# Meta keys of a head pair packed into one transpose and one block-diagonal product, in the last attention layer

## The diff under test

For one head pair, two query tiles and two heads give four groups of 16 meta probabilities. Before, each was turned by a transpose of its own (16 columns of output rows) into partitions 0 to 15, and each head had a product of its own with its 16 meta values. Now GpSimd packs the four groups into one tile of 64 columns (`meta_pack_pool`), one transpose turns them, ScalarE copies the two query tiles' blocks to their places, and one product with a block-diagonal tile of values serves both heads. To build that tile, GpSimd writes the 16 meta columns of a value chunk four times side by side (`meta_spread_pool`), TensorE turns these 64 columns, and ScalarE stores them in two halves, each scaled by a column of zeros and ones (`meta_half`). GpSimd's order: spreads 0 to 4, the masking of decays for pairs 0 and 1, spread 5, and then pack and masking by turns.

```diff
+        def meta_spread_pool(pool, v):
+            slot = (FOX_V[v] if v in FOX_V else v + VTURN["fv"]) % 4
+            pool.wait_ge(evac, (BSTART["fkq"] + FOX_V[v] if v in FOX_V else BSTART["fv"] + v) + 1)
+            if v >= 2:
+                pool.wait_ge(v_turned, TFIRST["fv"] + v - 1)
+            pool.tensor_copy(y_meta[:, v % 2, :].rearrange("p (r n) -> p r n", n=META),
+                             yb[:, slot, 0:META].unsqueeze(1).broadcast_to([P, 4, META])).then_inc(v_spread, 1)
+        def meta_turn_pe(pe, dst, v):
+            pe.wait_ge(v_spread, v + 1)
+            pe.transpose(dst[0:META4, 256:384], y_meta[:, v % 2, :], const("ident"))
+        def meta_store_act(act, v, src):
+            for b in range(2):
+                c = V0 + v * 384 + 256 + 64 * b
+                act.activation(scr[0:META4, c:c + 64], src[0:META4, 256 + 64 * b:320 + 64 * b], ACT.Copy,
+                               scale=meta_half[0:META4, b:b + 1]).then_inc(v_meta, 1)
+            act.wait_ge(v_meta, 2 * v + 2)
+        def meta_pack_pool(pool, a, s):
+            pool.wait_ge(p_norm, 2 * (a.head0 + 2 * s + 2))
+            if s > 0:
+                pool.wait_ge(pt_ready, a.head0 + 2 * s)
+            pool.tensor_copy(p_meta[:, :].rearrange("p (t h n) -> p t h n", t=2, h=2),
+                             prob[:, :, 0:2 * a.w0].rearrange("p h (t n) -> p t h n", t=2)[:, :, :, 0:META]).then_inc(p_packed, 1)
@@ late_turn_pe (proj_pe and last_early_turn alike)
             if ta is not None:
-                pe.transpose(dst[0:META, 256:384], y[:, ta:ta + META], const("ident"))
+                meta_turn_pe(pe, dst, j)
@@ late_store_act (store_v and last_early_store alike)
-                act.activation(v_cols(At(j), 256, 128, META), bank[2 + b % 2][0:META, 256:384], ACT.Copy).then_inc(late_meta, 1)
-                act.wait_ge(late_meta, j - LATE[name] + 1)
+                meta_store_act(act, j, bank[2 + b % 2])
@@ turn_pe
-            if a.pre:
-                if i // 2 > 0:
-                    pe.wait_ge(meta_copied, i // 2)
-                m0 = 256 * (i % 2)
-                pe.transpose(bank[1][0:a.pre, m0:m0 + 128], p[:, 0:a.pre], idn)
-                pe.transpose(bank[1][0:a.pre, m0 + 128:m0 + 256], p[:, a.w0:a.w0 + a.pre], idn)
             pe.transpose(dst[:, 0:128], p[:, c0:c0 + 128], idn)
             pe.transpose(dst[:, 128:256], p[:, c1:c1 + 128], idn)
-            pe.transpose(dst[:, 256:384], p[:, c1 + 128:c1 + 256], idn).then_inc(pt_ready, 1)
+            mm = pe.transpose(dst[:, 256:384], p[:, c1 + 128:c1 + 256], idn)
+            if a.pre and i % 2 == 1:
+                pe.wait_ge(p_packed, i // 2 + 1)
+                if i // 2 > 0:
+                    pe.wait_ge(meta_copied, 2 * (i // 2))
+                mm = pe.transpose(bank[1][0:META4, 0:128], p_meta[:, :], idn)
+            mm.then_inc(pt_ready, 1)
@@ turned_act
-                act.activation(probTA[0:a.pre, :], bank[1][0:a.pre, 0:512], ACT.Copy).then_inc(meta_copied, 1)
+                for t in range(2):
+                    act.activation(probTA[32 * t:32 * t + 32, 128 * t:128 * t + 128], bank[1][32 * t:32 * t + 32, 0:128],
+                                   ACT.Copy).then_inc(meta_copied, 1)
@@ pair_values_pe
-                pe.wait_ge(meta_copied, s + 1)
-                for i in pair:
-                    pe.matmul(dst[i % 2][:, 0:256], a.va(i), probTA[:, 256 * (i % 2):256 * (i % 2) + 256], start=True, stop=False,
-                              skip_group_check=True)
+                pe.wait_ge(meta_copied, 2 * s + 2)
+                pe.matmul(a.obank[:, 0:256], a.va(s), probTA[:, 0:256], start=True, stop=False, skip_group_check=True)
@@ GpSimd's program
-            for s in range(fox.pairs):
-                decay_pool(pool, s)
+            for v in range(LATE["fv"]):
+                meta_spread_pool(pool, v)
+            for s in (0, 1):
+                decay_pool(pool, s)
+            meta_spread_pool(pool, 5)
+            for s in range(fox.pairs):
+                if s == fox.pairs - 1:
+                    meta_spread_pool(pool, 6)
+                    meta_spread_pool(pool, 7)
+                meta_pack_pool(pool, fox, s)
+                if s + 2 < fox.pairs:
+                    decay_pool(pool, s + 2)
```

More of the change, by code:

```diff
@@ L205, in program @@
         scr = sb("scratch", SCR)
+        meta_half = sb("meta_half", 2)
+        y_meta = sb("y_meta", 128)[:, :].rearrange("p (b n) -> p b n", b=2)
+        p_meta = sb("p_meta", 64)
         repb = rowsb[0:16, :]
@@ L301, in program @@
         v_turned, v_stored, v_cleared = sems("v_turned v_stored v_cleared")
-        late_meta = sem("late_meta")
+        v_spread, v_meta, p_packed = sems("v_spread v_meta p_packed")
         y_sq, y_stat, y_rstd, y_norm, y_cos, y_sin, y_turned, y_done = sems(
@@ L755, in early_unit_pe @@
             unit_mm(pe, At(START[name] + j), bank[b % 4][:, 0:width(cols)], uhi, ulo, cols)
+        META4 = 4 * META
+        def meta_spread_pool(pool, v):
[20 more added lines that the diff above has]
+                             prob[:, :, 0:2 * a.w0].rearrange("p h (t n) -> p t h n", t=2)[:, :, :, 0:META]).then_inc(p_packed, 1)
         def proj_pe(pe, name, kind, cols, norm, sum_norm=None, meanwhile=(), done=0, end=True):
@@ L772, in turn @@
                     if ta is not None:
-                        pe.transpose(dst[0:META, 256:384], vy[:, (j + VTURN[name]) % 4, ta:ta + META], const("ident"))
+                        meta_turn_pe(pe, dst, j)
                     pe.transpose(dst[:, 0:128], vy[:, (j + VTURN[name]) % 4, t0:t0 + 128], const("ident"))
@@ L825, in store_v @@
                     if VTILES[name][2] is not None:
-                        act.activation(v_cols(g + j, 256, 128, META), bank[5 + j % 2][0:META, 256:384], ACT.Copy).then_inc(link.sem, 1)
-                        act.wait_ge(link.sem, link.next())
+                        meta_store_act(act, j, bank[5 + j % 2])
                     dst = v_cols(g + j, 0, 256, P) if name != "sv" else mv_cols(g + j)
@@ L990, in program @@
         fox = Heads("fox", 40, 8, META, lambda i: half(q_all[:, i // 2, FIRST], i), lambda i: half(k_all[:, i // 2, WHOLE], i),
-                    v_of, lambda i: v_of(i, 2), None, 0, FIRST)
+                    v_of, lambda s: scr[:, V0 + s * 384 + 256:V0 + s * 384 + 384], None, 0, FIRST)
         OUT_BANKS = {"out0": (0, 1, 3, 4, 2, 3, 0, 1), "out1": (2, 4, 5, 6, 2, 3, 0, 1), "out2": (3, 2, 1, 4, 3, 0, 1, 2), "out3": (2, 4, 5, 3, 0, 1, 2, 3)}
@@ L1308, in last_early_turn @@
                 pe.wait_ge(v_stored, v0 + v)
-                pe.transpose(bank[5][0:META, 256:384], y[:, 0:META], const("ident"))
+                meta_turn_pe(pe, bank[5], v)
                 pe.transpose(bank[5][:, 0:128], y[:, META:META + 128], const("ident"))
@@ L1385, in last_early_store @@
                 act.wait_ge(v_turned, TFIRST["fv"] + v + 1)
-                act.activation(v_cols(At(v), 256, 128, META), bank[5][0:META, 256:384], ACT.Copy).then_inc(link.sem, 1)
-                act.wait_ge(link.sem, link.next())
+                meta_store_act(act, v, bank[5])
                 act.activation(v_cols(At(v), 0, 256, P), bank[5][:, 0:256], ACT.Copy).then_inc(v_stored, 1)
@@ L1757, in first_dve @@
             dve.tensor_copy(rowsb[:, :], const("rep")).then_inc(consts_cast, 1)
+            sel = const("tailsel")
+            dve.tensor_tensor(meta_half[:, :], sel[:, 0:4:2], sel[:, 4:8:2], ALU.add).then_inc(consts_cast, 1)
             dve.wait_ge(kr_rot, 1)
@@ L2648, in _ @@
             act.wait_ge(v_cleared, 2)
+            act.wait_ge(consts_cast, 5)
             split_hi(act, At(START["ff"] + AHEAD))
```

## The program it belongs to

```python
def fox_attention(h, w_q, q_gain, w_out, k, v, c):
    q = rms_norm_2((h @ w_q).reshape(B, T, B_HEADS, HEAD_DIM), q_gain)
    for blk in range(T // BLOCK):
...
        s = jnp.einsum('bqhd,bshd->bhqs', q[:, q0:q1], k[:, :q1]) * scale
        decay = c[:, :, q0:q1, None] - c[:, :, None, :q1]
        s = jnp.where(causal, s + decay, -jnp.inf)
        p = jax.nn.softmax(s, axis=-1)
        outs.append(jnp.einsum('bhqs,bshd->bqhd', p, v[:, :q1]))
    return jnp.concatenate(outs, axis=1).reshape(B, T, B_W) @ w_out
```

## Where the time went without the edit

| | |
|---|---|
| time, median of 3 runs (lowest to highest) | 1261.33 us (1259.72 to 1262.12) |
| the profiled execution: time, span | 1260.32 us, 1258.5 us |
| TensorE matmul busy | 1240.2 us, 99% of the span |
| TensorE weight load busy | 1126.0 us, 89% |
| VectorE, ScalarE, GpSimd busy | 70%, 61%, 36% |
| granted TensorE clock, mean | 0.997 |
| chain that ended last, by engine | TensorE 76%, issue 7%, GpSimd 6%, VectorE 6% |

### Its profile

The page is one execution under the profiler, slowest core; times in us unless marked ns, Lnnn a source line. Parts: engine busy times, 40 slices in busy tenths (PEclk is TensorE's granted clock), DMA queues, the critical chain, the costliest instruction groups (busy, mean ns, idle before and its releaser), DMA issues.

```text
span 1258.5 us, 25346 instructions
## 1 busy us (share of the span) xinstructions
PE 1240.2 (99%) x8630; PEld 1126.0 (89%) x8630; DVE 885.9 (70%) x1558; ACT 769.3 (61%) x1487; POOL 453.4 (36%) x413
## 2 busy tenths in 40 slices
PE   8999999999999999999999899999999999999998
PEld 8988888888988988888889699999999889888887
DVE  5687887776576677778799975455547776877654
ACT  6576777765455577776566854444346776655433
POOL 2011477731000177761133037760001330688200
PEclk9999999999999999999999899999999999999999
DMA  7642566666755466657555056566556443665665
GB/s 263 187 139 82 180 194 190 186 219 207 214 180 160 141 187 190 186 182 234 168 168 153 20 166 184 169 181 184 170 167 193 146 140 105 186 191 186 207 193 153
DMA packets 65904, 218.65 MB, mean 174 GB/s; under 512 B 9168, under 2 KB 13472, under 8 KB 65696
## 3 DMA queue, kind: packets, MB, share of 16 engines
q1 hardware_dynamic: 63488, 210.99, 55.2%
q10 hardware_dynamic: 2336, 6.58, 1.7%
HBM read 214.04 MB, written 1.08 MB: 171 GB/s over the span
## 4 chain that ended last, share of the span: by engine, by line
PE 76%; issue 7%; POOL 6%; DVE 6%; ACT 2%; DMA 1%; POOLq 0%; SPq 0%; ACTq 0%; DVEq 0%
PE bank L377 19%; PE bank L361 12%; PE bank L363 11%; PE bank L362 11%; PE bank L378 10%; POOL scratch L660 3%; DVE wlo L345 2%; DVE uhi_ulo L443 1%; POOL ahi_alo L664 1%; POOL scratch L662 1%; PE bank L1034 1%; PE bank L1019 1%; PE bank L1016 1%; PE bank L1301 1%; DVE scratch L652 1%
## 5 line engine op out<-in xcount | busy, mean ns | idle before, releaser
L345 DVE TENSOR_TENSOR wlo<-raw,whi 128x1024 fp32r<-128x1024 f32 x390 | 502.6, 1300 | 156.9 <-ACT whi L340 155.3
L340 ACT ACTIVATE whi<-raw 128x1024 fp32r<-128x1024 f32 x390 | 406.7, 1047 | 176.8 <-PE bank L378 93.2
L377 PE MATMUL bank<-uhi_ulo,whi 128*128 128x512 f32 x960 | 336.5, 394 | 0.8 <-DVE uhi_ulo L443 0.7
L378 PE MATMUL bank<-uhi_ulo,wlo 128*128 128x256 f32 x960 | 269.2, 280 | 0.0
L361 PE MATMUL bank<-uhi_ulo,whi 128*128 128x272 f32 (+1 forms) x808 | 238.0, 295 | 1.8 <-DVE wlo L345 1.7
L363 PE MATMUL bank<-uhi_ulo,wlo 128*128 128x272 f32 (+1 forms) x808 | 231.2, 286 | 0.0
L362 PE MATMUL bank<-uhi_ulo,whi 128*128 128x272 f32 (+1 forms) x808 | 230.3, 285 | 0.0
L377 PEld LDWEIGHTS bank<-uhi_ulo,whi 128*128 128x128 f32 x960 | 180.2, 188 | 42.5 <-DVE uhi_ulo L443 1.7
L377 PE MATMUL bank<-ahi_alo,whi 128*128 128x512 f32 x608 | 212.4, 393 | 0.0
L378 PEld LDWEIGHTS bank<-uhi_ulo,wlo 128*128 128x128 f32 x960 | 180.4, 188 | 0.1
L378 PE MATMUL bank<-ahi_alo,wlo 128*128 128x256 f32 x608 | 170.5, 280 | 0.0
(11 more groups left out here) (319 smaller groups left out, 1851.0 us busy)
## 6 DMA issues: line engine op xcount, KB each, us to landing
raw<-stream SPq DMA_DIRECT2D x390, 512.0 KB, 3.7
scratch<-decay ACTq DMA_DIRECT2D x8, 416.0 KB, 4.1
scratch<-relh ACTq DMA_DIRECT2D x8, 384.0 KB, 3.9
scratch<-scratch SPq DMA_DIRECT2D x60, 34.0 KB, 2.6
constants<-consts SPq DMA_DIRECT2D x1, 1300.0 KB, 10.7
h<-xT SPq DMA_DIRECT2D x4, 256.0 KB, 5.1
out<-h SPq DMA_DIRECT2D x8, 128.0 KB, 3.7
raw<-stream SPq DMA_DIRECT2D x2, 256.0 KB, 5.3
```

The lines of the kernel that those rows point to most:

```text
L340: act.activation(whi[:, s, 0:w], raw[:, s, 0:w], ACT.Copy).then_inc(w_hi, 1)
L345: dve.tensor_tensor(wlo[:, s, 0:w], raw[:, s, 0:w], whi[:, s, 0:w].bitcast(F32), ALU.subtract).then_inc(w_lo, 1)
L377: pe.matmul(dst, hi, both[:, :, c0 + i, FIRST], start=first and i == 0, stop=end, skip_group_check=True)
L378: mm = pe.matmul(dst[:, 0:SEQ], lo, both[:, 0, c0 + i, FIRST], start=False, stop=end, skip_group_check=True)
```

## On the chip

Change in run time: +0.17%.

| | before | after |
|---|---|---|
| time, median | 1260.67 us (1259.3 to 1263.24, 22 runs) | 1262.67 us (1261.58 to 1265.14, 22 runs) |
| ratio to before | 1 | 1.0017, 95% interval 1.0011 to 1.0023 |
| span of the profiled execution | 1258.5 us | 1260.1 us |
| TensorE busy, matmul records | 1240.2 us, 8630 | 1240.8 us, 8590 |

The kernel became about 2.1 us slower (0.0017 x 1260.67; the medians lie 2.00 us apart). TensorE has 40 matmul records fewer and is no less busy. The rows of after that answer to those of before come first.

What follows compares the result with a forecast made beforehand. The prediction took TensorE, busy all 10 of 10 us at clock 1.00, to bound the last attention stage. Its sum, -2.6 + 1.4 + 3.4 = +2.2 us, gave 1263.5 us, 80% range 1260.0 to 1265.8.

Steps and rivals of the forecast that it cites:

- transposes saved: Last attention stage, TensorE: three transposes fewer per head pair, 0.11 us apart, eight pairs, 2.6 us saved.
- a changeover of TensorE's array: From the meta product, taken as 64 rows, to the value products: 0.20 us a pair, +1.4 us in the sum.
- one wait: At the turn of value chunk 5, TensorE stands for GpSimd's copy behind the masking until about 975.9: +3.4 us.
- the packs and copies of the other pairs fit in slack: In the other head pairs, the added copies and packs should fit in their slack; no time in the sum.
- two products side by side already used the whole array: Meta products of a pair: two of 64 columns already run side by side, one over 128 takes 0.43 us, gaining nothing.

## Looking back

### Why the prediction came true, and where two of its terms did not

The forecast was 1263.5 us, 2.2 us slower, and 2.1 us slower was measured (ratio 1.0017, interval 1.0011 to 1.0023). Its sum was: transposes saved, -2.6; a changeover of TensorE's array, +1.4; one wait, +3.4. The largest term was the right one. That the total came so close is luck: it holds a cost that is not there, the changeover, and lacks one of about the same size, the time lost behind the wait.

**The main cause is the wait.** GpSimd follows its program in order. The change put a small copy, of 0.23 us, behind eight maskings of 3.55 us together that themselves wait for a DMA, and made TensorE's turn of value chunk 5 wait for that copy. TensorE was full, so the wait of 2.79 us lengthened the stage of the last attention: 196.26 us before, 198.37 us with the change, 193.82 us with the change but without the wait. This is shown from both sides: with the copy moved ahead of the masking, nothing else changed, the kernel is faster than before (1258.71 us, ratio 0.9985, interval 0.9976 to 0.9994), and the wait put alone into the kernel before makes it slower (1264.56 us, ratio 1.0031, interval 1.0022 to 1.0041), its 2.53 us found again as 2.54 us of stage. The forecast took 3.4 us from the time at which the masking ended in the trace before; the two traces of the changed kernel have 2.79 and 3.43 us, depending on when the decays land against TensorE's progress.

**What the forecast did not have is the time lost behind the wait, 1.75 us, most of it to a low clock.** From the scores of the first pair to the norm behind the stage the changed kernel needs 91.03 us (975.27 to 1066.30) where the kernel without the wait needs 89.28 (973.91 to 1063.19). Of these 1.75 us, 1.19 us lie in the pair right behind the wait (10.18 against 8.99 us; in the second trace 1.25 us, 10.21 against 8.96 us with the wait filled). There TensorE, having stood for 2.79 us, worked at a granted clock of 0.54 and 0.60 in two windows of 2 us; in the second trace, having stood for 3.43 us, at 0.72, 0.50 and 0.92 (a level of half is 1.2 of 2.4 GHz). The other 0.55 us lie in the six later pairs, at a clock of 1.00; in the second trace TensorE stands there for a late square of ScalarE, and why that is late stays open. The forecast took it that the packs and copies of the other pairs fit in slack; with the copy of chunk 5 moved ahead they do, at 10.01 to 10.04 us a pair. With six products of constants in the wait the clock stayed at 1.00 in both traces, and beside the changed kernel at 1263.25 us the kernel took 1261.45 us; in an earlier timing, at ratio 1.0013, it could not be told from the changed kernel's 1.0017. After a wait of 2.53 us, in the one trace of the kernel before with the wait alone, the clock did not fall; which waits it follows is not settled by these runs. The Trainium skill, "TensorE: Matmul & The Clock Gate", section "What's actually happening", says that TensorE's clock is throttled by default and that its activity releases the throttle; these traces agree, with 0.50 in the lowest window and 1.00 where the wait was filled.

**The step that failed is the changeover, +1.4 us** (up to 1.6 us by the forecast's own figures, 0.20 us in each of eight pairs). The forecast took it that the one product stands on 64 rows and that the array would change its shape once more per pair. The tile of values and the turned probabilities have 128 rows, most of them zero, and the trace shows the product as 128*128. So no changeover is added, it moves: before, the two products of 64 columns paid 0.15 us and the values behind them, of the same shape, nothing (0.58 and 0.43 us); now the one product pays nothing and the values pay (0.43 and 0.58 us). With the copy moved ahead, parting the product again into two and keeping all else gave a ratio to before of 0.9984 against 0.9985 with one product. The mistake was to read the shape from the number of rows that hold values, and not from the access pattern in the code. The Trainium skill, "TensorEngine Tiling (Array Packing)", section "Key Properties", says that a change of the tiling mode drains TensorE; the 0.15 us that goes with the change of shape agrees.

**The saving of the transposes was sized right.** Three transposes 0.11 us apart in eight pairs are 2.6 us; with the wait removed a pair takes 10.01 to 10.04 us in place of 10.34 or 10.35, and the stage is 2.44 us shorter than before. That two products side by side already used the whole array, so that one product gains nothing, held too.

The terms add up, as differences between the same three traces must: -2.44 + 2.79 + 1.19 + 0.55 = +2.09 us, and the stage is 2.11 us longer (198.37 against 196.26). The forecast's +1.4 us for a changeover that is not there took the place of the 1.75 us behind the wait that it did not think of, and its 3.4 us for the wait is 0.6 us more than the 2.79 us of this trace.

### What to carry to other kernels

When a change gives a side engine new work, write down the order of that engine's program and look for what stands ahead of each new instruction, a DMA's arrival above all: here a copy of 0.23 us, queued behind maskings, held the full engine for 2.79 and 3.43 us, and one moved line turned this change from 0.17% slower into 0.15% faster. Price a wait of a full TensorE at its length and check the granted clock behind it as well. Before counting on a merged product, see from the chain whether the parts already run side by side.

### What the runs showed of the hardware

A copy of 128x64 on GpSimd took 0.24 us alone but 1.16 us when it began while VectorE's split with two inputs was running, and it ended 0.09 us behind that split. Timeline of VectorE and GpSimd in the changed kernel:
```profile
945.56 1.22 DVE L348 TENSOR_TENSOR wlo<-raw,whi 128x1024 fp32r<-128x1024 f32 x1
945.71 1.16 POOL L770 COPY y_meta<-scratch 128x64 f32<-128x64 f32 x1 [4.90 <-DVE scratch L938]
...
952.15 1.28 DVE L348 TENSOR_TENSOR wlo<-raw,whi 128x1024 fp32r<-128x1024 f32 x1
952.12 0.24 POOL L770 COPY y_meta<-scratch 128x64 f32<-128x64 f32 x1 [2.27 <-DVE scratch L938]
```
The copy that began 0.03 us before the split took 0.24 us, the one 0.15 us behind it 1.16 us. The Trainium skill, "GPSIMD Engine Reference", section "1. Specifications", says that GpSimd shares its SBUF interfaces with VectorE, with contention where a VectorE instruction has two SBUF inputs; these rows agree. A copy of the same size that began 0.15 us into a VectorE instruction with one of its inputs in PSUM took 0.24 us (1000.41 against 1000.26 us). So this small GpSimd copy had two durations, and which one it got went with VectorE's schedule.
